# SwiGLU 1 of a macaron decoder layer in two phases: gate and up projections as seven block products on normalised x, hidden rows through DRAM, then one down product in PSUM

## Chip, cores and metric

The kernel is one program for all 8 cores of a Trainium2 chip. The metric is the device time of the slowest core in microseconds (us). A core runs five engines side by side: PE (TensorE, matmuls; its weight loads are listed as PEld), DVE (VectorE), ACT (ScalarE), POOL (GpSimd) and SP (SyncE, which here only issues DMAs).

## What is computed

One layer on x of 1024 tokens by 1024 features, F = 2816 hidden features, float32:

```python
x = x + 0.5 * swiglu(rmsnorm(x, norm_ffn1), w_ffn1_in, w_ffn1_out)   # SwiGLU 1: what is changed
x = x + mixer(rmsnorm(x, norm_mix))       # attention, pooling and short-conv heads
x = x + 0.5 * swiglu(rmsnorm(x, norm_ffn2), w_ffn2_in, w_ffn2_out)   # SwiGLU 2
return rmsnorm(x, norm_final)

def swiglu(h, w_in, w_out):
    gate, up = split(h @ w_in, 2)         # 1024 -> 2 x 2816
    return (silu(gate) * up) @ w_out      # 2816 -> 1024
```

Every core computes SwiGLU 1 and the keys and values for all 1024 tokens (rolled, so that its own 128 stand last), and what follows for its own 128 tokens only.

## The kernel before

**Layout.** Features lie on partitions and tokens along the free dimension: `xt` is x as 8 blocks (index k) of 128 features by 1024 tokens. The hidden features are cut into 22 chunks of 128, two of which are a group (11 groups). A PSUM bank holds 128 x 512 float32, so a chunk of 1024 tokens takes two of the 8 banks.

**Precision.** Every operand of a large matmul is split in two float32r parts: ACT copies the value to the high part (`split_hi`, line 458), DVE subtracts it from the value to get the low part (`split_lo`, `lo_part`, line 789). A block product is then three matmuls (`PASSES`: low x high, high x low, high x high; `product`, line 1258).

**Work of a group.** Four projections (gate and up of two chunks) of 48 matmuls each: 8 blocks k, two halves of the tokens, three passes. Then the down product of the group before: 8 output blocks, two halves, two chunks, three passes, 96 matmuls. That is 288 matmuls of 128 x 128 weights by 512 tokens a group. The norm's factor is put in behind the projections: the gain of the norm is multiplied into x (`xg`), while the factor of a token, 1/rms (`r_rows`), is multiplied into gate and up as DVE reads them from PSUM (`hidden`, line 783). So the first projections need no norm; they start on the first block of x and the first part of the weights (`FIRST_PARTS`), and the sum of squares runs beside them (`sum_rows`, `inverse_rms`, `spread_rms`). The down product of each group is added to `xt` by eight DVE instructions (`update`, line 863).

**Order.** All queues are written out by hand and wait on semaphores. SP loads weights in the order of their use into two raw buffers of 1 MB. On PE the order is: gate and up of group 0, then for each further group its four projections and the down product of the one before, then the last down product, then the projections of the mixer, which begin with the keys (`N_K0`). The mixer, the output projection and SwiGLU 2 follow and are not changed, but for counts of semaphores and for the updates around the hand-over.

Of the kernel before, what the change touches and what calls it, by code (L numbers as in the profile page):

```python
# [27 lines left out]
P = 128  # L28
# [51 lines left out]
X_END = KD * GROUPS  # L80
# [25 lines left out]
def trunk(nc, xt_in, w1_in, w1_out, wm_in, wm_out, w_pool, w2_in, w2_out, vectors, inv_in,  # L106
          key_mask, gain_in, out):
    with ExitStack() as ctx:
# [93 lines left out]
        squares = at(at_h0, "squares", [P, KD, T], F32)  # L202
# [66 lines left out]

        x_loaded = [sem("x_loaded%d" % k) for k in range(KD)]  # L270
# [3 lines left out]
        raw_loaded = (sem("raw_loaded_even"), sem("raw_loaded_odd"))  # L274
        out_w_loaded = [sem("out_w_loaded%d" % i) for i in range(4)]
# [58 lines left out]
        def raw_of(n):  # L334
# [5 lines left out]
            return raw[:, n % 2, 0:KD * width], raw_loaded[n % 2], 16 * ((n + 1) // 2)  # L340

        def first_part(part):

            ks = FIRST_PARTS[part]
            return ks, slice(ks.start * PAIR, ks.stop * PAIR)
# [11 lines left out]
        def _(sp):  # L357
# [22 lines left out]
            def load_x(k):  # L380
                sp.dma_start(xt[:, k, :], xt_in[k * P:(k + 1) * P, :]).then_inc(x_loaded[k], 16)  # L381
# [1305 lines left out]
```

## Time and profile before

| what | value |
|---|---|
| three runs of the kernel | 1010.28, 1010.66, 1032.28 us |
| median, from which changes are counted | 1010.66 us |
| profiled execution: span from first to last instruction, slowest core (core 6) | 1009.1 us |
| spans of the eight cores in it | 1002.9 to 1009.1 us |
| what the runs show beyond the span (1010.66 - 1009.1) | 1.6 us |

The profile is of one execution. The profile of an instruction gives its engine, its line in the kernel, what it wrote and read, and what ended the idle time ahead of it. A PE row of the timeline covers a run of matmuls; as matmuls are pipelined, the time from the start of one row to the start of the next is what such a run costs, and the duration of a single matmul is longer than its share. A float32 matmul (not float32r) leaves two records.

### The profile page before, as it was taken

The page shows a single profiled execution, that of the slowest core. Times are in us where ns is not written, and L with a number is a line of the kernel's source. Part 1 is how long each engine was busy: PE and PEld are TensorE (multiplying, and loading weights), DVE is VectorE, ACT ScalarE, POOL GpSimd, SP SyncE. Part 2 cuts the span into 40 slices and gives each one's busy share as a digit, 9 for nine tenths or more (in the row PEclk, how much of TensorE's full clock was granted, in tenths as well). Part 3 has the DMA queues.
Part 4 walks back from the last instruction along what each step waited for, and adds up shares of the span by engine and source line. Part 5 has one row for each costly group of instructions (what it writes and reads, how often), then busy time and mean ns, then how long its engine had stood idle before and what let it go on. Part 6 is the DMA issues. An engine that isn't in the chain of part 4 may idle for free.

```text
span 1009.1 us, 11310 instructions; the slowest of 8 cores (1002.9 to 1009.1 us)
## 1 busy us (share of the span) xinstructions
PE 986.4 (98%) x4930; PEld 834.2 (83%) x4930; DVE 546.9 (54%) x538; ACT 294.2 (29%) x293; POOL 7.3 (1%) x21
## 2 busy tenths in 40 slices
PE   8999999999999999999999999999999999999886
PEld 6788888888888888888888888888889998769885
DVE  5563633536236254263352633625856785889776
ACT  5431112011102021020201111102444634686654
POOL 0000000000000000000000000000020000000000
PEclk9999999999999999999999999999999999999999
DMA  8221210302102112021030210301202430699991
GB/s 259 76 84 43 84 42 1 126 1 67 59 1 91 35 35 91 1 83 42 1 125 1 84 42 1 110 15 44 84 9 58 152 120 7 217 300 303 295 314 73
DMA packets 65394, 90.13 MB, mean 89 GB/s; under 512 B 1760, under 2 KB 57120, under 8 KB 65344
## 3 DMA queue, kind: packets, MB, share of 16 engines
q1 hardware_dynamic: 64848, 88.41, 28.2%
q8 instruction: 39, 0.64, 0.3%
q0 software_dynamic: 352, 0.73, 0.2%
q10 hardware_dynamic: 144, 0.26, 0.1%
q14 instruction: 11, 0.09, 0.0%
HBM read 88.87 MB, written 0.52 MB: 89 GB/s over the span
## 4 chain that ended last, share of the span: by engine, by line
PE 84%; DMA 8%; DVE 4%; issue 1%; ACT 1%; SPq 1%; ACTq 0%; DVEq 0%
PE ps L1258 80%; DMA raw<-in_w_in 7%; DMA raw<-in_w_out 2%; DVE w_cols L789 1%; PE ps L1421 1%; DVE pt L789 1%; PE ps L1485 0%; SPq L381 0%; PE ps L1423 0%; PE ps L1284 0%; DVE minus_max L1087 0%; PE ps L1506 0%; DVE w_b L789 0%; PE ps L1487 0%; DVE y_parts L783 0%
## 5 line engine op out<-in xcount | busy, mean ns | idle before, releaser
L1258 PE MATMUL ps<-xg,w_a 128*128 128x512 f32 x1248 | 289.1, 390 | 2.2 <-DVE xg L792 2.2
L1258 PEld LDWEIGHTS ps<-xg,w_a 128*128 128x128 f32 x1248 | 233.8, 188 | 51.4 <-DVE xg L792 3.0
L1258 PE MATMUL ps<-xg,w_b 128*128 128x512 f32 x1056 | 245.4, 391 | 2.0 <-DVE w_b L789 2.0
L1258 PEld LDWEIGHTS ps<-xg,w_b 128*128 128x128 f32 x1056 | 199.1, 189 | 44.2 <-DVE w_b L789 2.4
L1258 PE MATMUL ps<-hid,w_o 128*128 128x512 f32 x960 | 219.2, 389 | 0.0
L1258 PEld LDWEIGHTS ps<-hid,w_o 128*128 128x128 f32 x960 | 180.2, 188 | 37.4
L783 DVE TENSOR_TENSOR tmp<-ps,r_rows 128x1024 f32<-128x1024 f32 x44 | 53.9, 1224 | 262.0 <-PE ps L1258 261.9
L863 DVE SCALAR_TENSOR_TENSOR xt<-ps,xt 128x1024 f32<-128x1024 f32 x88 | 106.4, 1221 | 44.0 <-PE ps L1258 44.0
L458 ACT ACTIVATE hid<-tmp 128x1024 fp32r<-128x1024 f32 x22 | 23.3, 1060 | 226.7 <-DVE tmp L783 226.7
L500 ACT ACTIVATE tmp<-tmp 128x1024 f32<-128x1024 f32 x22 | 23.3, 1060 | 188.3 <-DVE tmp L783 188.3
L783 DVE TENSOR_TENSOR tmp<-tmp 128x1024 f32<-128x1024 f32 x44 | 53.9, 1225 | 25.5 <-ACT tmp L500 24.8
L1258 PE MATMUL ps<-w_cols,xg 128*128 128x256 f32 x528 | 67.0, 284 | 0.5 <-DVE xg L792 0.4
L1258 PEld LDWEIGHTS ps<-w_cols,xg 128*128 128x128 f32 x528 | 64.7, 190 | 1.8 <-issue 0.6
L458 ACT ACTIVATE w_o<-raw 128x2048 fp32r<-128x2048 f32 x10 | 19.2, 1919 | 130.5 <-PE ps L1258 130.5
L789 DVE TENSOR_TENSOR w_cols<-raw,w_cols 128x2048 fp32r<-128x2048 f32 x22 | 50.2, 2286 | 4.5 <-ACT w_cols L458 4.4
L458 ACT ACTIVATE w_cols<-raw 128x2048 fp32r<-128x2048 f32 x22 | 41.9, 1915 | 25.6 <-DMA raw<-in_w_in 21.5
L789 DVE TENSOR_TENSOR w_a<-raw,w_a 128x2048 fp32r<-128x2048 f32 (+2 forms) x21 | 43.8, 2083 | 7.8 <-ACT w_a L458 7.7
L458 ACT ACTIVATE w_a<-raw 128x2048 fp32r<-128x2048 f32 (+2 forms) x21 | 36.6, 1744 | 14.1 <-PE ps L1258 7.2
L789 DVE TENSOR_TENSOR hid<-tmp,hid 128x1024 fp32r<-128x1024 f32 x22 | 27.0, 1226 | 25.3 <-ACT hid L458 25.3
L1258 PE MATMUL ps<-w_rows,hid_t 128*128 128x512 f32 x132 | 32.7, 396 | 7.4 <-DVE hid_t L789 7.4
L1258 PEld LDWEIGHTS ps<-w_rows,hid_t 128*128 128x128 f32 x132 | 24.0, 188 | 13.0 <-issue 8.2
L789 DVE TENSOR_TENSOR w_b<-raw,w_b 128x2048 fp32r<-128x2048 f32 x11 | 25.1, 2285 | 5.2 <-ACT w_b L458 5.2
(175 smaller groups left out, 692.8 us busy)
## 6 DMA issues: line engine op xcount, KB each, us to landing
raw<-in_w_in SPq DMA_DIRECT2D x43, 1024.0 KB, 13.1
raw<-in_w_out SPq DMA_DIRECT2D x22, 1024.0 KB, 9.0
raw<-in_wm_in SPq DMA_DIRECT2D x9, 1024.0 KB, 5.7
out_w<-in_wm_out SPq DMA_DIRECT2D x4, 1024.0 KB, 12.7
xt<-in_xt SPq DMA_DIRECT2D x7, 512.0 KB, 12.4
raw<-in_wm_in SPq DMA_DIRECT2D x1, 1056.0 KB, 5.6
xt<-in_xt SPq DMA_DIRECT2D x2, 256.0 KB, 4.4
raw<-in_w_in SPq DMA_DIRECT2D x2, 256.0 KB, 5.7
```

The source lines that it names most:

```text
L458: return act.activation(dst, src, ACT.Copy)
L500: act.activation(tmp[:, 1, :], tmp[:, 0, :], ACT.Sigmoid).then_inc(sigmoid_ready, 1)
L783: return dve.tensor_tensor(out=dst, in0=a, in1=b, op=ALU.mult)
L789: return dve.tensor_tensor(out=dst, in0=value, in1=f32(hi), op=ALU.subtract)
L863: dve.scalar_tensor_tensor(out=xt[:, k, :], in0=unit(k % 4), scalar=0.5, in1=xt[:, k, :], op0=ALU.mult, op1=ALU.add).then_inc(x_updated, 1)
L1258: ins = pe.matmul(dst, w_of(a, k), x_of(b, k), start=first and k == ks[0] and (a, b) == PASSES[0], stop=last and k == ks[-1] and (a, b) == ...
L1421: pe.matmul(near_banks(name)[:, i, :, :], w_a[:, HI, k, feats], xg[:, :, k, OWN - HALO:], start=k == 0, stop=False)
```

## The change

SwiGLU 1 becomes two phases.

**Opening.** x is loaded by halves of its tokens, and every half is normalised before its first matmul: squares on ACT, their sums on PE, root and one Newton step, the factor spread over 128 partitions in bank 7, and `x_norm` on DVE multiplies x by gain and factor in place; then high and low parts are taken (`x_half`). Group 0 is computed in the ordinary way from these (`first_blocks`). Then DVE builds four mixtures of the blocks of x (`x_mixture`).

**Phase 1.** For each of the 20 remaining matrices m (gate and up of groups 1 to 10; m even is gate, m odd is up; weights of 1024 x 256), weights and x are each seen as 2 x 2 blocks (512 input features by 128 output features; 512 input features by 512 tokens). Seven products of blocks take the place of eight. Each is 4 blocks k by three passes, 12 matmuls into one bank. They run in the order P1, P6, P5, P7, P2, P3, P4; P2, P3 and P4 accumulate on the banks of P1, P5 and P7. For every product the block of weights, or a sum of blocks (`form_sums`), is split in two parts (`form_high`, `form_low`) into a ring of 8 slots; DVE adds the products up (`u2_sum`, `c22_begin`, `c22_end`, `c12_sum`, `c21_sum`, `c11_use`, `others_use`). The two hidden chunks of a group are stored to DRAM (`hid_rows`, 1 MB a group).

**Phase 2.** For each half of the output features, all 22 hidden chunks are read back (`load_chunk`: 256 KB of w_out and 512 KB of hidden rows), split, and multiplied; the sum over all of F stays in the 8 banks (`second_chunk`, 24 matmuls a chunk, 44 chunks). x, which the norm has overwritten, is loaded again, and `update` runs once for each k rather than 11 times.

The diff, cut to its core:

```diff
+CHUNKS = F // P
+PH = KD // 2
+FORMS, RING, AHEAD = 7, 8, 5
+P1, P6, P5, P7, P2, P3, P4 = range(FORMS)
+BANK_OF = (0, 1, 2, 3, 0, 2, 3)
+MATS = 2 * (GROUPS - 1)
+DEPTH_B, AHEAD_B = 4, 3
...
         @block.sync
...
+            for k in range(2):
+                load_x(0, k)
             sp.dma_start(vec[:, :], vectors).then_inc(vec_loaded, 16)
-            sp.dma_start(xt[:, 0, 0:BANK], xt_in[0:P, 0:BANK]).then_inc(x_first_loaded, 16)
-            load_first(0)
...
+            for k in range(2, KD):
+                load_x(0, k)
+            load_columns(0, 0)
+            for k in range(KD):
+                load_x(1, k)
+            load_columns(1, 0)
+            for m in range(MATS):
...
+                    sp.wait_ge(form_split, FORMS * (m - 1))
+                load_columns(m, group_of(m))
+                if m >= 2 and m % 2 == 0:
+                    store_hidden(m // 2 - 1)
+            store_hidden(GROUPS - 2)
+            for v in range(DEPTH_B):
+                load_chunk(v)
+            store_hidden(GROUPS - 1)
+            for v in range(DEPTH_B, 2 * CHUNKS):
+                load_chunk(v)
+                if X_AGAIN <= v < X_AGAIN + KD:
+                    load_x_again(v - X_AGAIN)
...
         @block.gpsimd
+            for k in range(1, KD):
+                pool.wait_ge(squared, KD + k + 1)
...
+                pool.tensor_tensor(out=squares[1][:, 0, :], in0=squares[1][:, 0, :],
+                                   in1=squares[1][:, k, :], op=ALU.add).then_inc(squares_added, 1)
...
         @block.scalar
+            for k in range(KD):
+                square_half(0, k)
+            root_step(0, slice(0, NT // 2))
+            first_gate_hi(0)
+            first_gate_hi(1)
+            for k in range(KD):
+                x_part_hi(0, k)
+                square_half(1, k)
+            act.wait_ge(raw_loaded[1], 16)
+            copy(flat(w_b, HI), raw[:, 1, 0:KD * PAIR]).then_inc(first_hi, 1)
...
         @block.vector
+            inverse_rms(0, ps[:, 4:8, 0], slice(0, NT // 2))
+            first_gate_lo(0)
+            first_gate_lo(1)
+            x_half(0)
+            dve.wait_ge(first_hi, 3)
+            lo_part(flat(w_b, LO), raw[:, 1, 0:KD * PAIR], flat(w_b, HI)).then_inc(first_split, 1)
+            inverse_rms(1, column_sums(2, NT // 2), slice(NT // 2, NT))
+            x_half(1)
...
+            for m in range(MATS):
+                for i in range(FORMS):
+                    at_step = FORMS * m + i
+                    if at_step + AHEAD + 1 < FORMS * MATS:
+                        form_sums(at_step + AHEAD + 1)
+                    if i == 0 and m > 0:
+                        c21_sum(m - 1)
+                    if i == 1 and m > 0:
+                        others_use(m - 1)
+                    if i == 2:
+                        u2_sum(m)
+                    if i == 3:
+                        c22_begin(m)
+                    if i == 4:
+                        c22_end(m)
+                    if i == 5:
+                        c11_use(m)
+                    if i == 6:
+                        c12_sum(m)
+                    if at_step + AHEAD < FORMS * MATS:
+                        form_low(at_step + AHEAD)
+                    if m == MATS - 1 and i >= 3:
+                        chunk_low(i - 3)
...
         @block.tensor
+            def strassen_product(m, i):
+                pe.wait_ge(form_split, FORMS * m + i + 1)
...
+                if i == P2:
+                    pe.wait_ge(p1_copied, m + 1)
+                elif i == P3:
+                    pe.wait_ge(c22_summed, 2 * m + 1)
+                elif i == P4:
+                    pe.wait_ge(c22_summed, 2 * m + 2)
...
+                for k in range(PH):
+                    for a, b in PASSES:
+                        ins = pe.matmul(dst, w_forms[:, s % RING, a, k, :], x_forms[i][:, b, k, :],
...
+            def second_chunk(v):
+                g, f = v // CHUNKS, v % CHUNKS
+                pe.wait_ge(chunk_split, 2 * v + 1)
+                pe.wait_ge(chunk_split, 2 * v + 2)
...
+            first_blocks(0, 0)
+            first_blocks(1, 0, {1: back_sums, 4: lambda: spread_rows(1, NT // 2, NT // 2, NORM_BANK)})
+            first_blocks(0, 1)
+            first_blocks(1, 1)
+            for m in range(MATS):
+                for i in range(FORMS):
+                    strassen_product(m, i)
+            for v in range(2 * CHUNKS):
+                second_chunk(v)
```

**Order of PE, before.** Group 1 in SwiGLU 1: the last two projections and the first part of the down product of group 0; the names in brackets are the semaphores waited for.

```order
L1258 MATMUL ps<-xg,w_a 128x512 [waits gate_scaled]
L1258 MATMUL ps<-xg,w_a 128x512 x47
L1258 MATMUL ps<-xg,w_b 128x512 [waits up_scaled]
L1258 MATMUL ps<-xg,w_b 128x512 x47
L1258 MATMUL ps<-hid_76,w_o 128x512 [waits gate_scaled,hidden_split,weights_split]
L1258 MATMUL ps<-hid_76,w_o 128x512 x11
L1258 MATMUL ps<-hid_76,w_o 128x512 [waits up_scaled]
L1258 MATMUL ps<-hid_76,w_o 128x512 x11
```

A projection has one wait for 48 matmuls, a down product one for every 12.

**Order of PE, now.** The products P2, P3, P4 of the first matrix and P1, P6 of the second; `x_form_119`, `120`, `121` are the blocks of x for P2, P3, P4, and `x_form_115`, `116` those for P1, P6.

```order
L1659 MATMUL ps<-x_form_119,w_forms 128x512 [waits p1_copied,form_split]
L1659 MATMUL ps<-x_form_119,w_forms 128x512 x11
L1659 MATMUL ps<-x_form_120,w_forms 128x512 [waits c22_summed,form_split]
L1659 MATMUL ps<-x_form_120,w_forms 128x512 x11
L1659 MATMUL ps<-x_form_121,w_forms 128x512 [waits c22_summed,mixture_split,form_split]
L1659 MATMUL ps<-x_form_121,w_forms 128x512 x11
L1659 MATMUL ps<-x_form_115,w_forms 128x512 [waits hidden_ready,form_split]
L1659 MATMUL ps<-x_form_115,w_forms 128x512 x11
L1659 MATMUL ps<-x_form_116,w_forms 128x512 [waits hidden_ready,form_split]
L1659 MATMUL ps<-x_form_116,w_forms 128x512 x11
```

All products now have 12 matmuls between waits, and P3 and P4 wait for a sum that DVE has to make first (`c22_summed`).

**Order of DVE, now, from the split of the last mixture to `c22_begin` of the first matrix**; the row of `xt<-ps,xt` with `p1_copied` is `u2_sum`, the one with `u2_ready` is `c22_begin`.

```order
L991 TENSOR_TENSOR x_form_121<-xt,x_form_121 128x2048 [waits mixture_hi]
L985 TENSOR_TENSOR xt<-ps,xt 128x512 [waits first_gated,first_ready] x4
L991 TENSOR_TENSOR w_forms<-w_sums,w_forms 128x512 [waits form_hi]
L991 TENSOR_TENSOR w_forms<-raw,w_forms 128x512 [waits form_hi]
L988 TENSOR_TENSOR w_sums<-raw 128x512 [waits raw_loaded_odd]
L1062 TENSOR_TENSOR w_sums<-w_sums,raw 128x512 [waits form_summed]
L988 TENSOR_TENSOR xt<-ps,xt 128x512 [waits p1_copied,products_done]
L991 TENSOR_TENSOR w_forms<-raw,w_forms 128x512 [waits form_hi]
L988 TENSOR_TENSOR xt<-ps,xt 128x512 [waits u2_ready,products_done]
```

Before, DVE had no such instructions: its work for a group was the multiplications of `hidden`, the low parts and eight updates.

## Rows read from the trace of the kernel before

**Rows 1.** The page: busy time by engine, and the granted TensorE clock in 40 slices.

```profile
PE 986.4 (98%) x4930; PEld 834.2 (83%) x4930; DVE 546.9 (54%) x538; ACT 294.2 (29%) x293; POOL 7.3 (1%) x21
PEclk9999999999999999999999999999999999999999
```

**Rows 2.** Timeline of PE: start us, length us, operation, count.

```profile
60.35 11.04 PE L1258 MATMUL ps<-xg,w_a 128*128 128x512 f32 x48
71.23 11.04 PE L1258 MATMUL ps<-xg,w_b 128*128 128x512 f32 x48
...
713.15 21.92 PE L1258 MATMUL ps<-hid,w_b_rows 128*128 128x512 f32 x96
734.91 13.77 PE L1258 MATMUL ps<-xg,w_a 128*128 128x512 f32 x60
```

**Rows 3.** Busy time by stretch: from:to, length, busy us (count), clock, DMA share, GB/s.

```profile
400.00:500.00 100.00, 100.00 (x443) 82.84 (x442) 38.74 (x30) 13.70 (x12) 0.00 (x0) 1.00 0.10 32
```

**Rows 4.** Timeline of the opening, with what ended the idle time.

```profile
5.02 0.75 DVE L792 SCALAR_TENSOR_TENSOR xg<-xt,vec,xg 128x512 fp32r<-128x512 f32 x1 [5.02 <-ACT xg L461]
5.36 0.63 ACT L458 ACTIVATE w_a<-raw 128x512 fp32r<-128x512 f32 x1 [0.47 <-DMA raw<-in_w_in]
6.03 0.69 DVE L789 TENSOR_TENSOR w_a<-raw,w_a 128x512 fp32r<-128x512 f32 x1 [0.25 <-ACT w_a L458]
...
12.35 1.15 ACT L461 ACTIVATE xg<-xt,vec 128x1024 fp32r<-128x1024 f32 x1 [0.75 <-DMA xt<-in_xt]
...
16.35 1.06 ACT L458 ACTIVATE w_a<-raw 128x1024 fp32r<-128x1024 f32 x1 [0.85 <-DMA raw<-in_w_in]
17.44 1.22 DVE L789 TENSOR_TENSOR w_a<-raw,w_a 128x1024 fp32r<-128x1024 f32 x1 [0.62 <-ACT w_a L458]
...
25.26 1.15 ACT L461 ACTIVATE xg<-xt,vec 128x1024 fp32r<-128x1024 f32 x1 [1.49 <-DMA xt<-in_xt]
```

**Rows 5.** Timeline: the second weights land and are split; PE goes on; sums, root, spreading.

```profile
29.52 1.92 ACT L458 ACTIVATE w_b<-raw 128x2048 fp32r<-128x2048 f32 x1 [2.16 <-DMA raw<-in_w_in]
31.47 2.29 DVE L789 TENSOR_TENSOR w_b<-raw,w_b 128x2048 fp32r<-128x2048 f32 x1 [2.60 <-ACT w_b L458]
...
33.82 8.72 PE L1258 MATMUL ps<-xg,w_b 128*128 128x512 f32 x30 [1.99 <-DVE w_b L789]
...
42.38 1.84 PE L1284 MATMUL ps<-ones,tmp 128*128 128x2 f32 x16
...
44.25 0.17 DVE L827 TENSOR_SCALAR ms<-ps 128x8 f32<-128x8 f32 x1 [5.36 <-PE ps L1284]
...
45.54 0.17 DVE L783 TENSOR_TENSOR r_col<-root,newton 128x8 f32<-128x8 f32 x1
46.94 1.04 PE L1291 MATMUL ps<-ident,r_col 128*128 128x128 f32 x8
```

**Rows 6.** Busy time by stretch around the wait at 31.8 us, columns as in rows 3.

```profile
10.00:12.00 2.00, 1.29 (x6) 0.71 (x4) 0.89 (x1) 1.59 (x2) 0.00 (x0) 1.00 0.98 311
...
32.00:33.00 1.00, 0.00 (x0) 0.00 (x0) 1.00 (x1) 1.00 (x2) 0.00 (x0) 1.00 0.06 19
...
36.00:37.00 1.00, 1.00 (x4) 0.81 (x3) 0.90 (x2) 0.52 (x1) 0.00 (x0) 0.50 1.08 377
```

**Rows 7.** Groups by shape: line, engine, operation, count, busy us, mean ns, idle before.

```profile
L863 DVE SCALAR_TENSOR_TENSOR xt<-ps,xt 128x1024 f32<-128x1024 f32 x88 | 106.4, 1221 | 44.0 <-PE ps L1258 44.0
...
L500 ACT ACTIVATE tmp<-tmp 128x1024 f32<-128x1024 f32 x22 | 23.3, 1060 | 188.3 <-DVE tmp L783 188.3
...
L789 DVE TENSOR_TENSOR pt<-ps,pt 128x512 fp32r<-128x512 f32 x16 | 10.2, 680 | 0.6 <-ACT pt L458 0.4
```

**Rows 8.** DMA issues: count, size, and us from issue to landing (median).

```profile
raw<-in_w_out SPq DMA_DIRECT2D x22, 1024.0 KB, 9.0
...
out_x<-x_out SPq DMA_DIRECT2D x1, 256.0 KB, 2.2
```

**Rows 9.** Busy time in a stretch of SwiGLU 2, columns as in rows 3.

```profile
920.00:940.00 20.00, 20.00 (x145) 18.77 (x144) 17.39 (x13) 11.49 (x11) 0.00 (x0) 1.00 1.01 299
```

More of the change, by code:

```diff
@@ L274, in trunk @@
         raw_loaded = (sem("raw_loaded_even"), sem("raw_loaded_odd"))
+        chunk_loaded = [sem("chunk_loaded%d" % i) for i in range(DEPTH_B)]
+        hid_stored = sem("hid_stored")
         out_w_loaded = [sem("out_w_loaded%d" % i) for i in range(4)]
@@ L339, in raw_of, with tokens, x_block @@
             width = VALF if n == N_VF else PAIR
[L340 to L345, printed above, removed]
+            return raw[:, n % 2, 0:KD * width], raw_loaded[n % 2], 16 * (GROUPS + n // 2 + 1)
+        def tokens(half):
+            return slice(half * BANK, (half + 1) * BANK)
+        def x_block(half, k):
+            form = ((P1, P2), (P4, P3))[half][k // PH]
+            return x_forms[form], k % PH
@@ L495, in own_root_step @@
                                bias=ms_part[:, 0:1]).then_inc(root_ready, 1)
-            def hidden(c, chunks=range(2)):
-                for f in chunks:
-                    act.wait_ge(gate_scaled, 2 * c + f + 1)
-                    act.activation(tmp[:, 1, :], tmp[:, 0, :], ACT.Sigmoid).then_inc(sigmoid_ready, 1)
-                    if f == 0 and c > 1:
-                        act.wait_ge(x_psum_ready, KD * (c - 1))
-                    act.wait_ge(hidden_ready, 2 * c + f + 1)
-                    copy(hid[c % 2][:, HI, f, :], tmp[:, 0, :]).then_inc(hidden_hi, 1)
@@ new lines, in first_sigmoids, with mixture_high @@
+            def first_sigmoids(half):
+                for f in range(2):
+                    act.wait_ge(first_ready, 2 * half + 1)
+                    wait(act, first_gated, 2 * half + f - 1)
+                    act.activation(r_rows[:, tokens(f)], ps[:, 2 * half + f, :], ACT.Sigmoid)\
+                        .then_inc(first_sigmoid, 1)
+            def mixture_high(n, i):
+                act.wait_ge(mixture_ready, MIXTURE_AT[i])
+                copy(x_forms[i][:, HI, :, :], x_mixture(i)).then_inc(mixture_hi, 1)
@@ new lines, in x_part_lo, with x_half @@
+            def x_part_lo(half, k):
+                form, j = x_block(half, k)
+                dve.wait_ge(x_hi, KD * half + k + 1)
+                lo_part(form[:, LO, j, :], xt[:, k, tokens(half)], form[:, HI, j, :])\
+                    .then_inc(x_split, 1)
+            def x_half(half):
+                dve.wait_ge(r_bcast_ready, half + 1)
+                x_norm(half, 0)
+                for k in range(KD):
+                    if k + 1 < KD:
+                        x_norm(half, k + 1)
+                    x_part_lo(half, k)
@@ new lines, in _ @@
+            c21_sum(MATS - 1)
+            others_use(MATS - 1)
+            for v in range(2 * CHUNKS):
+                if v == CHUNKS:
+                    for k in range(PH):
+                        update(k)
+                if DEPTH_B <= v + AHEAD_B < 2 * CHUNKS:
+                    chunk_low(v + AHEAD_B)
+                if CHUNKS + 1 < v <= CHUNKS + 1 + PH:
+                    gain_lo(v - CHUNKS - 2, V_MIX)
+                    if v > CHUNKS + 2:
+                        sum_square(v - CHUNKS - 2)
```

741 lines of the change are left out of this document (464 added, 277 removed).

## The prediction

> **What bounds the kernel now.** I read the page first: PE is busy 98% of the span, DVE 54%, ACT 29%, and the granted clock stands at 9 tenths or more in all 40 slices [rows 1]. So the question is how many matmuls PE issues, and where it waits. The timeline of PE gives the price of one: the row of 48 matmuls at 60.35 is followed at 71.23, and the 96 of the last down product go from 713.15 to 734.91, so 10.88/48 and 21.76/96, both 0.2267 us. That holds for projections with one wait for 48 matmuls and for down products with one for every 12 [rows 2]: a wait that is already met costs nothing. The windows show the middle of SwiGLU 1: PE is busy in all of 400 to 500 us, clock 1.00, with DVE at 39% and 32 GB/s of DMA [rows 3]. PE waits only in the opening, while x and the first weights land [rows 4, 5]. SwiGLU 1 has 3168 matmuls, 718.1 us of the 734.91 until the mixer's keys begin; the rest, 16.8 us, is opening. What follows the keys' start (1009.1 - 734.91 = 274.2 us) is not touched.
>
> **Removed from PE.** Gate and up of groups 1 to 10 take 20 x 96 = 1920 matmuls; seven products of 12 for each of 20 matrices make 1680. The down product keeps 1056 (44 chunks of 24), group 0 its 192. 240 matmuls less at 0.2267: **-54.4 us**. The shape stays 128 x 512 and every matmul keeps its own weight load, so I keep the price.
>
> **Added in the opening.** Before, the first projections run on raw x, and PE starts group 1 at 60.35 [rows 2]. Now the first matmul needs a half of x, its norm, and the weights of gate, in this order of bytes: 2.1 MB of x, then 1 MB of weights, then 2.1 MB and 1 MB. Before, the pieces with as many bytes ahead landed at 12.35 (third block of x) and 16.35 (last part of gate's weights), then 25.26 and, for up's weights, 29.52 [rows 4, 5]. I take these times.
> - The norm: last square 0.6 after 12.35, four two-column matmuls (16 records took 1.84, so 8 take 0.9), sums to factor 1.5 (44.25 to 45.71), four transposes 0.5 [rows 5]: 16.1, bounds 15.5 to 18. It lies beside the weights.
> - The weights land at 16.35; ACT 1.06, DVE twice about 1.2 [rows 4]: 19.75. Then `x_norm` twice and one low part, 0.7 + 0.7 + 0.6: PE starts at 21.85. DVE feeds a block every 1.3 us, PE takes 6 x 0.2267 = 1.36 for it. The 48 matmuls end at 32.7, and at 34.5 with a slow clock (below). Up's weights are split by 33.8, as before [rows 5], so they are in time.
> - The second half's norm hangs on this: its sums go out after 6 matmuls of up (36.8), its transposes after 24 (41.4), x_half takes DVE 10.4, to 51.85. PE has 144 matmuls, the sums and transposes (1.4) from 34.5, and would be free for phase 1 at **68.5, +8.1** against 60.35. The sums of squares on POOL have no like row; 0.5 to 2 us for each add leave them hidden, at 3 us they would cost 5.
> - DVE is then late. Until `c22_begin` it has, from 51.85 on, four mixtures and four splits of 2048 elements (2.29 less some 0.07 of overlap, 17.6 in all [rows 5]), 8 instructions of `first_gate` and `first_hidden`, 14 sums and low parts of weights, `u2_sum` and `c22_begin` itself (24 at 0.61, from 680 ns less the overlap, 14.6 [rows 7]), and 3.9 of links and waits for ACT, 1.9 of it ahead of the last mixture's split. P1 is ready about 69.55 (**+1.05**). P3 of the first matrix needs `c22_begin`, which stands on DVE behind the last mixture's split, `first_hidden`, two low parts, two sums, `u2_sum` and a low part: 87.95. PE comes there at 69.55 + 5 x 2.72 = 83.15: **+4.8**. P3 and P4 queue behind it, and all of phase 1 after them. This is the step that I trust least; bounds 0 and 10.
> - The clock. After PE's wait of 1.99 us the clock fell to 0.50, 1.2 GHz, in 36 to 37 us, and 30 matmuls took 8.56 (33.82 to 42.38) instead of 6.80, a loss of 1.8 [rows 5, 6]. Idle pieces of about 1 us at 8 to 13 us left it at 1.00 [rows 6]. I count 1.9 at PE's start (it is in the 34.5) and **+1.9** after the wait at P3; bounds 0 and 1.9 each.
>
> The Trainium skill ("TensorE: Matmul & The Clock Gate", The HAM clock gate) has the throttled state as the default and activity as what lifts it; rows 6 agree (0.50 behind an idle stretch, 1.00 otherwise). By that rule both falls are certain, which is what the sum has; without them it would be 3.7 less.
>
> **Phase 1 in its steady state.** A matrix takes PE 84 x 0.2267 = 19.04. DVE has 17 instructions of 512 elements (4 sums, 7 low parts, 6 sums from PSUM) at 0.61 and one of 1536 at 1.7: 12.1, 64% of the time. ACT has 8 of 512 at 0.56 and sigmoids of about 1.1 a matrix (1060 ns for 1024 elements [rows 7]): 5.6. Nothing goes past one product's 2.72 by more than one step: the worst is the step of `others_use` for a gate, where DVE waits for ACT's copy and sigmoid (2.3) and ends 1.9 late; then `c22_begin` is done 2.4 into its step, and P3 asks for it 3 us later. So 0, with this margin. The hidden store of 1 MB has 24 us until its rows are written anew (a store of 256 KB took 2.2; four times that is 8.8 [rows 8]).
>
> **Phase 2.** A chunk takes PE 24 x 0.2267 = 5.44. DVE has 0.6 + 1.15 for it (and 2.5 of gain and squares for four chunks), ACT 0.6 + 1.06 (and 2.2): under 4.4. DMA brings 0.786 MB, 145 GB/s, for eight chunks 241 GB/s with x loaded again; the same queue moved 299 GB/s in SwiGLU 2 [rows 9]. A load of 1 MB landed in 9.0 [rows 8]; here it has three to four chunks, 16 to 21 us. At the hand-over the first hidden rows can go out when P1 of the last matrix is done, 16.3 us before PE needs them, and take about 9 with both splits. At half of phase 2 `update` frees a pair of banks in 1.15 where PE takes 1.36. So 0. The end has four updates where there were eight; PE did not wait there before, so nothing is gained.
>
> **Sum.** -54.4 + 8.1 + 1.05 + 4.8 + 1.9 = **-38.5 us**. The profiled execution's span becomes 970.6; with the 1.6 us outside the span this is 1010.66 - 38.5 = **972.2 us**. Own range of this case: without late DVE and slow clocks -48, with landings and DVE 5 us worse each -28: 962 to 983.
>
> **Rivals.**
> 1. *Small waits at each matrix.* Seven handshakes a matrix between three engines; if one costs 1 us at each of 20 matrices without a fall of the clock, +20: 992. For it: 12 matmuls leave DVE and ACT only 2.72 us; against it: DVE at 64%, and waits every 12 matmuls were free before. Half of this case lies under 990.4.
> 2. *P3 is late at every matrix (the slow side).* The wait at `c22_begin` that I expect once comes at all 20, because DVE doesn't catch up. A wait of 2 us also brings the slow clock, 1.9 us more [rows 5, 6]: 3.9 x 20 = 78, giving 1050. It decides from 1.9 us a matrix (38.5/20). Against it: DVE has 6.9 us to spare in each matrix and would make up 5 us in the first. The skill's page on the clock gate has this mechanism under "A second HAM failure mode: psum-queue depth-cycling": banks cycled so that PE idles for moments, and a clock that goes up and down.
> 3. *Phase 2 follows DMA.* If loads come one behind another at the 9.0 us a MB of rows 8, a chunk takes 6.7 instead of 5.44: 1.3 x 44 = +56, 1028. Against it: four chunks are in flight, and 299 GB/s in rows 9.
> 4. *Dearer opening.* If x lands 5 us later than before's pieces and PE's wait at P3 doubles, with both clocks: +12 to +15, about 986.
> That it doesn't do what it says can be left out: the order of PE's instructions shows seven times 12 matmuls a matrix.
>
> **Chances.** Forecast 0.79, rival 1 0.10, rival 2 0.03, rival 3 0.04, rival 4 0.04. The likeliest case gives 972.2. The range reaches from 962 (all bounds of the opening at their cheap ends) to 990, which takes in rival 4 and half of rival 1 and leaves about 0.15 outside. A measurement tells about 2% from no change, that is below 990.4 or above 1030.9: faster 0.79 + 0.04 + 0.05 = 0.88; slower 0.03; same 0.09.
>
> **What would show it.** Right: PE's rows of 12 matmuls start every 2.72 us from the second matrix on, and chunks every 5.44; PE's first 128 x 512 matmul near 22 us, a wait near 83 us ahead of P3, with clock 0.50 behind it; phase 1 ends near 457, the keys begin near 696. Wrong: a wait that repeats at each matrix (rivals 1, 2, by its semaphore), DMA as releaser in phase 2 (rival 3), a first matmul after 27 us (rival 4), or a matmul that costs other than 0.2267 with weights and x in their new places.

## The result, and the profile after

The changed kernel takes 985.28 us (median of 4 runs, 984.6 to 985.59) against 1010.66: a ratio of 0.9737, 95% interval 0.9717 to 0.9757, so 26.6 us less (25.4 by the difference of the medians). The forecast had 38.5 less and 972.2 us: the direction and the removed work hold, the gain is 12 to 13 us smaller. The time lies 2 us above the range that the forecast gave for its own case (962 to 983) and next to the price of rival 4 (about 986), but not for rival 4's reasons, as will be seen. The profiled execution took 984.6 us with a span of 982.7 on core 4; 973.2 to 982.7 over the cores. Single times below are those of core 4 where nothing else is said. Runs in which the cores of one die (a chip has two, of four cores each) showed a lower mean clock than the others' are in no ratio; in one experiment too few others were left for one.

The page of the changed kernel: busy time of the two engines, granted clock and DMA rate in 40 slices.

```profile
PE 950.4 (97%) x4746; PEld 804.8 (82%) x4746; DVE 606.6 (62%) x801; ACT 385.0 (39%) x508; POOL 18.1 (2%) x28
...
PEclk7899999999999999999999999999999999999998
...
GB/s 243 100 1 65 65 87 128 43 86 102 70 86 65 107 86 46 126 43 129 232 316 259 179 129 150 155 145 22 94 4 114 141 86 2 304 295 287 308 311 36
```

Against [rows 1], PE has 36.0 us less to do and DVE 60 us more. Before had no slice of the clock below 9 tenths; now two stand at the start and one at the end. PE is still the bound of nearly everything, so the reader has to look for the few places where it waits. Its groups, by line, with the idle time ahead of them:

```profile
L1659 PE MATMUL ps<-x_form,w_forms 128*128 128x512 f32 x1680 | 382.9, 390 | 5.0 <-DVE xt L988 4.2 <-DVE w_forms L991 0.8
...
L1584 PE MATMUL ps<-hid,w_forms 128*128 128x512 f32 x1056 | 241.4, 391 | 2.0 <-DVE xt L988 2.0
```

1680 products wait 5.0 us in all, 1056 down matmuls 2.0. The first of these waits is the one that was forecast. A stretch of phase 1, which answers to [rows 3]:

```profile
300.00:400.00 100.00, 100.00 (x443) 82.81 (x442) 65.36 (x96) 29.85 (x47) 0.00 (x0) 1.00 0.30 94
```

443 matmuls in 100 us as before: the same 0.2267 us for each, though DVE is now busy 65% where it was 39%, and DMA moves 94 GB/s instead of 32.

The opening, to be read beside [rows 4, 5] (timeline of the changed kernel: start, length, engine, operation):

```profile
6.84 2.77 PE L1696 MATMUL ps<-ones,squares 128*128 128x2 f32 x24
...
13.79 4.83 PE L1696 MATMUL ps<-ones,squares 128*128 128x2 f32 x22
18.73 0.16 DVE L1016 TENSOR_SCALAR ms<-ps 128x4 f32<-128x4 f32 x1 [18.73 <-PE ps L1696]
...
20.11 2.36 DVE L991 TENSOR_TENSOR w_a<-raw,w_a 128x1024 fp32r<-128x1024 f32 x2
...
24.67 14.03 PE L1584 MATMUL ps<-x_form,w_a 128*128 128x512 f32 x48 [3.36 <-DVE x_form L991]
...
25.09 0.69 DVE L991 TENSOR_TENSOR x_form<-xt,x_form 128x512 fp32r<-128x512 f32 x1
...
25.44 11.69 POOL L578 TENSOR_TENSOR squares<-squares 128x512 f32<-128x512 f32 x7 [23.51 <-ACT squares L622]
...
26.36 1.12 DVE L991 TENSOR_TENSOR x_form<-xt,x_form 128x512 fp32r<-128x512 f32 x1
...
36.26 3.02 DVE L991 TENSOR_TENSOR w_b<-raw,w_b 128x2048 fp32r<-128x2048 f32 x1 [0.28 <-ACT w_b L602]
...
39.34 1.67 PE L1584 MATMUL ps<-x_form,w_b 128*128 128x512 f32 x6 [0.64 <-DVE w_b L991]
```

Three things are to be seen. The two-column matmuls of the sums of squares cost 0.115 us each at first (2.77/24) and 0.22 later (4.83/22); the windows put the granted clock at 1.00 up to 10 us, 0.58 in the mean of 10 to 12, and 0.50, which is 1.2 GHz, from 12 on. So the mean square is ready at 18.73, and the low parts of gate's weights stand behind it in DVE's order and start at 20.11, although the weights had landed. Then the same subtraction of 128x512 takes DVE 0.69 us until GpSimd starts adding squares, and 1.12 us while it does; up's low part takes 3.02 us instead of the 2.29 of [rows 5]. Third, up starts at 39.34, where the forecast had 34.5.

The first matrix of phase 1, and the clock behind the wait (timeline, then windows with columns as in [rows 3]):

```profile
88.03 0.68 DVE L991 TENSOR_TENSOR w_forms<-w_sums,w_forms 128x512 fp32r<-128x512 f32 x1
...
91.75 0.68 DVE L988 TENSOR_TENSOR xt<-ps,xt 128x512 f32<-128x512 f32 x1
...
92.58 7.59 PE L1659 MATMUL ps<-x_form,w_forms 128*128 128x512 f32 x26 [4.17 <-DVE xt L988]
```

```profile
92.00:94.00 2.00, 1.42 (x4) 1.16 (x4) 2.00 (x4) 0.27 (x1) 0.00 (x0) 0.56 0.39 86
94.00:96.00 2.00, 2.00 (x7) 1.59 (x6) 1.44 (x3) 1.36 (x3) 0.00 (x0) 0.59 0.94 240
96.00:98.00 2.00, 2.00 (x11) 1.63 (x10) 2.00 (x5) 0.62 (x2) 0.00 (x0) 1.00 1.07 398
```

P3 waits 4.17 us for `c22_begin` (forecast 4.8). Behind it the clock is low for 4 us (0.56 and 0.59). From P3 at 92.58 to the end of phase 1 at 461.45 are 368.9 us for 1620 matmuls, 367.3 at 0.2267 and 1.6 for the clock (forecast 1.9).

The hand-over to phase 2 is where a zero of the forecast fails:

```profile
455.06 0.63 ACT L602 ACTIVATE w_forms<-w_sums 128x512 fp32r<-128x512 f32 x1 [7.88 <-DMA hid_raw<-hid_rows]
...
458.79 0.63 ACT L602 ACTIVATE w_forms<-w_sums 128x512 fp32r<-128x512 f32 x1 [2.14 <-DMA hid_raw<-hid_rows]
...
461.45 4.24 PE L1584 MATMUL ps<-hid,w_forms 128*128 128x512 f32 x18
461.54 0.69 DVE L985 TENSOR_TENSOR xt<-ps,xt 128x512 f32<-128x512 f32 x1
461.86 0.63 ACT L602 ACTIVATE w_forms<-w_sums 128x512 fp32r<-128x512 f32 x1 [1.50 <-DMA hid_raw<-hid_rows]
...
463.77 0.63 ACT L602 ACTIVATE w_forms<-w_sums 128x512 fp32r<-128x512 f32 x1 [0.33 <-DMA hid_raw<-hid_rows]
...
465.82 1.22 DVE L991 TENSOR_TENSOR hid<-hid_raw,hid 128x1024 fp32r<-128x1024 f32 x1
466.95 0.68 DVE L988 TENSOR_TENSOR xt<-ps,xt 128x512 f32<-128x512 f32 x1
...
467.69 12.55 PE L1584 MATMUL ps<-hid,w_forms 128*128 128x512 f32 x47 [2.00 <-DVE xt L988]
```

The first chunk's rows are in time, as forecast: PE begins it at 461.45 without a wait. But after 18 matmuls it stands still for C21 (466.95), the sum that `c21_sum` makes. In DVE's order that stands behind the low parts of chunks 0 to 3, the last of them `chunk_low(3)` (465.82). Each of these needs ACT's high part of its chunk, and ACT had waited for the loads ahead of all four (7.88, 2.14, 1.50 and 0.33 us). From 461.45 to the keys at 704.71 are 243.3 us, for 1056 matmuls that need 239.4: 2.0 us of wait and 1.8 of slow clock behind it (0.50 from 468 to 470 us, 0.72 from 470 to 472). Core 0 has none of this, core 7 a wait of 1.27, the mean over the cores is 241.5.

The keys begin at 704.71 instead of 696.4 (+8.3). What follows them takes 278.0 us where the sum had 274.2 (+3.8); over the cores it is 275.5 in the mean, and was 274.4 before. 8.3 + 3.8 is the shortfall of the profiled execution but for 0.3.

### The profile page after: what moved, and what is told of

Same layout as the page of the kernel before. It is cut to its first block, busy times and chain, and to the rows that moved or that the text cites. A ratio compares the mean times of both kernels' runs of the same rounds, so it can differ in the third digit from the quotient of the medians.

```text
span 982.7 us, 11847 instructions; the slowest of 8 cores (973.2 to 982.7 us)
## 1 busy us (share of the span) xinstructions
PE 950.4 (97%) x4746; PEld 804.8 (82%) x4746; DVE 606.6 (62%) x801; ACT 385.0 (39%) x508; POOL 18.1 (2%) x28
## 4 chain that ended last, share of the span: by engine, by line
PE 77%; DMA 10%; DVE 7%; ACT 2%; issue 2%; SPq 2%; ACTq 0%; DVEq 0%
PE ps L1659 37%; PE ps L1584 36%; DMA raw<-in_w_in 7%; DMA raw<-in_w_out 2%; DVE x_form L991 1%; PE ps L1780 1%; SPq L467 1%; DVE xt L1042 1%; DVE xt L1062 1%; PE ps L1696 1%; DMA hid_raw<-hid_rows 1%; DMA xt<-in_xt 1%; ACT x_form L602 1%; DVE w_cols L991 1%; DVE xt L985 1%
## 5 line engine op out<-in xcount | busy, mean ns | idle before, releaser
L1659 PE MATMUL ps<-x_form,w_forms 128*128 128x512 f32 x1680 | 382.9, 390 | 5.0 <-DVE xt L988 4.2
L1659 PEld LDWEIGHTS ps<-x_form,w_forms 128*128 128x128 f32 x1680 | 316.1, 188 | 71.8 <-DVE w_forms L991 5.8
L1584 PE MATMUL ps<-hid,w_forms 128*128 128x512 f32 x1056 | 241.4, 391 | 2.0 <-DVE xt L988 2.0
L1584 PEld LDWEIGHTS ps<-hid,w_forms 128*128 128x128 f32 x1056 | 199.3, 189 | 43.9 <-DVE xt L988 2.4
L602 ACT ACTIVATE w_forms<-w_sums 128x512 fp32r<-128x512 f32 x124 | 75.5, 624 | 198.5 <-DVE w_sums L1062 164.0
L991 DVE TENSOR_TENSOR hid<-hid_raw,hid 128x1024 fp32r<-128x1024 f32 x44 | 53.9, 1225 | 111.4 <-ACT hid L602 111.4
L988 DVE TENSOR_TENSOR xt<-ps,xt 128x512 f32<-128x512 f32 x100 | 68.8, 688 | 62.0 <-PE ps L1659 62.0
L991 DVE TENSOR_TENSOR w_forms<-w_sums,w_forms 128x512 fp32r<-128x512 f32 x124 | 84.6, 683 | 24.5 <-ACT w_forms L602 24.3
L985 DVE TENSOR_TENSOR xt<-xt 128x1536 f32<-128x1536 f32 x20 | 35.1, 1756 | 34.5 <-ACT xt L691 34.4
L1584 PE MATMUL ps<-xg,w_a 128*128 128x512 f32 x192 | 45.3, 392 | 0.0
L1584 PEld LDWEIGHTS ps<-xg,w_a 128*128 128x128 f32 x192 | 35.6, 188 | 7.3
L985 DVE TENSOR_TENSOR xt<-ps,xt 128x512 f32<-128x512 f32 x24 | 16.3, 689 | 28.0 <-ACT xt L686 19.1
## 6 DMA issues: line engine op xcount, KB each, us to landing
xt<-in_xt SPq DMA_DIRECT2D x8, 512.0 KB, 12.1
```

What stands on the lines that cost most here:

```text
L602: return act.activation(dst, src, ACT.Copy)
L985: return dve.tensor_tensor(out=dst, in0=a, in1=b, op=ALU.mult)
L988: return dve.tensor_tensor(out=dst, in0=a, in1=b, op=ALU.add)
L991: return dve.tensor_tensor(out=dst, in0=value, in1=f32(hi), op=ALU.subtract)
L1584: ins = pe.matmul(dst, w_of(a, k), x_of(b, k), start=first and k == ks[0] and (a, b) == PASSES[0], stop=last and k == ks[-1] and (a, b) == ...
L1659: ins = pe.matmul(dst, w_forms[:, s % RING, a, k, :], x_forms[i][:, b, k, :], start=i in (P1, P6, P5, P7) and k == 0 and (a, b) == PASSES[ ...
```

## The experiments

All are set against the kernel before on the same chip. The changed kernel ran again on the chip of the first three edits; the others ran on two further chips and are compared with it by the ratios, each known to 0.15 to 0.3%, so a difference between two of them is known to 2 or 3 us. A "stage" is its mean over the eight cores of the profiled execution. Between executions of the same opening, gate's first matmul comes at 23.9 to 25.0 in this mean.

**The changed kernel again.** 

> The changed kernel again, as the measure of the next three. All theories: 0.974 of the kernel before (985 us). In the trace of the slowest core: first matmul of gate near 24.7 us, group 0's 192 matmuls end near 73.5, P3 of the first matrix starts near 92.6 after 4.2 us idle, phase 1 ends near 461.5, the keys' first matmul near 704.

0.9738 (0.9722 to 0.9754), 985.41 us. Stages: gate's first matmul 24.6; from there to P1 of the first matrix 49.8, the same on each core within 0.1; from P1 to phase 2 387.9; phase 2 241.1; keys at 703.4; from there to the end 275.7.

**Order at the first matrix.**

```
 form_low(4)
-mixture_low(3, P4)
 first_hidden(0)
 first_hidden(1)
+u2_sum(0)
+c22_begin(0)
+form_low(AHEAD)
+mixture_low(3, P4)
```

ACT's copy of P1 (`copy_p1(0)`), which `u2_sum` needs, goes ahead of its high part of P4's mixture in the same way.

> VectorE's and ScalarE's order at the first matrix alone is changed: the 4 products of first_hidden, U2, C22 and P3's low part come ahead of P4's mixture. My theory: the 4.2 us wait at P3 and the 1.7 us of slow clock behind it are only this order; both go, P3 starts at 88.4 in place of 92.6 and the kernel loses 5.9 us (979 us). Rival: the work of VectorE between 74 and 92 us (16 us of instructions) is what is short, in whatever order; then the wait moves to P4 or to P1 of the next matrix (P4's mixture 4 us late) and the time stays within 1 us of the changed kernel (985).

0.9694 (0.968 to 0.9708), 980.33 us: 4.5 us less than the changed kernel by the ratios. Core 2:

```profile
83.77 6.05 PE L1663 MATMUL ps<-x_form,w_forms 128*128 128x512 f32 x26
91.48 6.86 PE L1663 MATMUL ps<-x_form,w_forms 128*128 128x512 f32 x29 [1.66 <-DVE xt L989]
```

P3 has no wait; 1.66 us come back at P4, for `c22_end`, and the clock stays at 1.00. The stage from P1 to phase 2 falls from 387.9 to 383.2. The wait was one of order; of my rival a part is true, as 1.66 us came back one product later. The gain is 4.5 where I had expected 5.9.

**Order at the hand-over.**

```
-if m == MATS - 1 and i >= 3:
-    chunk_low(i - 3)
+if m == MATS - 1 and i >= 5:
+    chunk_low(i - 5)
 c21_sum(MATS - 1)
+chunk_low(2)
 others_use(MATS - 1)
+chunk_low(3)
```

> Only the place of the low parts of chunks 0 to 3 in VectorE's order is changed (behind C11, C12 and C21 of the last matrix). My theory: the hand-over's 2.0 us wait and 1.8 us of slow clock come from C21 standing behind low parts that wait for DMA; the keys begin 3.9 us earlier (700.8) on core 4 and the kernel takes 3 to 4 us less (981.5). Rival: the chunks' rows are what is late, and the wait comes back at chunk 1, 2 or 3: the same 985. Second rival: the slowest core is set by its end (SwiGLU 2's weights by DMA), and 4 us less at the keys give back only 0 to 2 us.

0.9706 (0.969 to 0.9722), 981.84 us, 3.2 less. Core 4:

```profile
462.04 13.31 PE L1586 MATMUL ps<-hid,w_forms 128*128 128x512 f32 x58
462.24 0.69 DVE L988 TENSOR_TENSOR xt<-ps,xt 128x512 f32<-128x512 f32 x1
```

C21 now runs beside the first chunk, PE waits on no core, and phase 2 takes 239.4 on every core (on core 4 462.04 to 701.40), just 1056 x 0.2267. By stage phase 2 is 1.7 us shorter, and phase 1 0.5, as waits of some cores at the last P4 are gone too; the rest of the 3.2 is within the noise of the opening. Neither rival holds.

**Front sums on DVE.**

```
+for k in range(1, KD):
+    dve.wait_ge(squared, k + 1)
+    ...
+    add(squares[0][:, 0, :], squares[0][:, 0, :], squares[0][:, k, :])
-inverse_rms(0, ps[:, 4:8, 0], slice(0, NT // 2))
+inverse_rms(0, column_sums(2, NT // 2), slice(0, NT // 2))
```

> The sums of the first half's squares on VectorE as the squares come, with 4 matmuls of 2 columns in place of 32 on TensorE. My theory: first matmul of gate at 21.9 us instead of 24.7, since the norm is then ready before the weights' low parts (19.75), which is the time that I had forecast; the slow-clock stretch moves with it, and the kernel takes 2.8 us less (982.5). Rival: x is what is late (last square at 13.0) and the slow clock lasts to 30.9 in any case: matmuls moved into the slow clock do half, so only 1.4 us are gained (984).

0.9709 (0.9691 to 0.9727), 981.96 us, 2.9 less. Core 4:

```profile
13.04 0.69 DVE L987 TENSOR_TENSOR squares<-squares 128x512 f32<-128x512 f32 x1 [0.43 <-ACT squares L621]
13.79 1.87 PE L1604 MATMUL ps<-ones,squares 128*128 128x2 f32 x8 [6.75 <-DVE squares L987]
...
17.60 2.36 DVE L990 TENSOR_TENSOR w_a<-raw,w_a 128x1024 fp32r<-128x1024 f32 x2 [0.43 <-ACT w_a L601]
...
22.15 2.47 PE L1589 MATMUL ps<-x_form,w_a 128*128 128x512 f32 x5 [3.81 <-DVE x_form L990]
```

The weights' low parts now wait for the weights, and gate starts at 22.15, as the forecast had it (21.85). The 2.2 us (24.6 to 22.4 in the mean) are still there at the keys (703.4 to 701.2). The 8 two-column records take 1.87 us even so, twice what I had used.

**Additions of squares from GpSimd to DVE; more matmuls ahead of gate; both.**

```
 lo_part(flat(w_b, LO), ...)
+for k in range(1, KD):
+    add(squares[1][:, 0, :], squares[1][:, 0, :], squares[1][:, k, :])
...
+for _ in range(6):
+    pe.matmul(ps[:, 3, 0:P], ident[:, :], ident[:, :], start=True, stop=True)
 spread_rows(0, 0, NT // 2, NORM_BANK)
+for _ in range(12):
+    pe.matmul(ps[:, 3, 0:P], ident[:, :], ident[:, :], start=True, stop=True)
```

The first four added lines are the edit of the additions, which also lets PE's sums of the second half go out three blocks (18 matmuls) of up later; the last four are that of the matmuls.

> GpSimd's 7 additions of squares are VectorE's, behind the low part of up's weights; the sums that follow come three blocks later. Two theories of the opening. One (the forecast's step read literally): VectorE feeds TensorE, and its 1.11 us in place of 0.69 while GpSimd adds costs 2.0 us on every core; up's first matmul comes 12.7 us behind gate's first in place of 14.68, and the kernel takes 2 us less (983.3). The other, mine: both engines end nearly together; on a core whose clock stays at 0.50 for 6 us from gate's first matmul, its 48 matmuls need 14.0 us in any case, and only 0.6 us are gained there, 2 us on a core at 1.00 early; the kernel takes 0.6 to 1.5 us less (984.4). VectorE's 128x512 subtractions should be 0.69 us throughout, up's low part 2.3.

> 18 more matmuls of 128 columns into an unused bank before gate's first matmul (6 behind the sums of squares, 12 behind the transposes). Theory: they keep TensorE busy, and the granted clock is 1.00 earlier than 6 us behind gate's first matmul. But with GpSimd adding beside it VectorE delivers up's low part 14.6 us behind gate's first matmul whatever the clock does, so the kernel's time stays (within 0.5 of 985.4). Rival: the clock alone sets it; then 2 to 3 us are gained. The stretch from gate's first matmul to up's should stay 14.68 us by the first, and fall to about 11.5 us by the rival.

> Both edits together. Mine: neither the clock nor VectorE holds now; gate's 48 matmuls take 11 to 12 us, up's first comes 12 us behind gate's first in place of 14.68, and the kernel takes 2.7 us less (982.7), more than the two edits apart give in sum (0.6 + 0). Rival: the edits add, 0.6 us or 2 us.

GpSimd's work gone: 0.9732 (0.9718 to 0.9747), no difference. All of DVE's subtractions are back at 0.68 us and up's low part at 2.29, so GpSimd beside it was what slowed them. Up comes 13.1 us behind gate instead of 14.7. But the 7 additions take DVE 5.5 us, and P1 then waits 3.54 us instead of 0.82 (core 5) and comes 50.9 us behind gate instead of 49.8:

```profile
33.27 2.29 DVE L984 TENSOR_TENSOR w_b<-raw,w_b 128x2048 fp32r<-128x2048 f32 x1 [1.63 <-ACT w_b L595]
35.48 5.46 DVE L981 TENSOR_TENSOR squares<-squares 128x512 f32<-128x512 f32 x7
...
74.15 15.53 PE L1658 MATMUL ps<-x_form,w_forms 128*128 128x512 f32 x60 [3.54 <-DVE w_forms L984]
```

The clock falls to 0.50 behind this wait (76 to 78 us), and the 60 matmuls take 15.53 us instead of 13.92. Even so P3 starts 18.08 us behind P1 on every core, as in the changed kernel; its own wait is 1.5 to 2.6 us on seven cores instead of 4.2. DVE sets the start of P3, and PE's clock ahead of it costs nothing.

More matmuls: 0.9727 (0.9712 to 0.9741), no difference either. The clock does come up before gate starts (windows of PE, core 4: length, busy and count, granted clock, DMA share, GB/s):

```profile
20.00:22.00 2.00, 2.00 (x11) 0.50 1.00 309
22.00:24.00 2.00, 2.00 (x14) 0.62 1.03 316
24.00:26.00 2.00, 2.00 (x17) 1.00 0.98 333
```

and 48 matmuls take 12.18 us instead of 14.03, yet up waits for its low part to 38.94. On this core P1 comes 49.0 us behind gate instead of 49.8, but only because the added matmuls held gate up: from the moment when DVE first reads the sums of squares (18.31 here, 18.73 in the changed kernel) to P1 it is 55.8 us in both, and 55.7 to 55.8 on every core of the changed kernel and on cores 2 to 7 of this execution. Both together: up comes 11.7 us behind gate, and P1 comes 49.6 us behind it, where it was 49.8. This is the experiment without a ratio; its fastest run, 982.64, is like that of the changed kernel (983.2). I had expected 2.7 us from this pair, and that is a miss: they only moved PE's wait to P1. From the norm to P1 DVE's chain of work is the bound, and what PE's clock does there costs the changed kernel nothing.

**Three edits together**, with `c22_end(0)` also ahead of P4's mixture.

> Three edits together: VectorE's order at the first matrix (now with C22's second part ahead of P4's mixture as well, since the run before showed 1.65 us of the wait back at P4), the chunks' low parts behind C21, and the front sums on VectorE. If they are independent they add: 5.9 + 3.9 + 2.8 = 12.6 us less at the keys' first matmul (mean over the cores 703.4 before, 690.8 now), and 972.8 us in all, the forecast's time. Rival: each core has its own slack, and phase 1 gives part back at waits that were hidden (P4 of later matrices, the second norm): 976 or more.

0.9616 (0.9603 to 0.9629), 972.89 us: 12.3 us below the changed kernel, 38.8 below the one before. This is the fastest of all. Core 4:

```profile
72.33 47.90 PE L1671 MATMUL ps<-x_form,w_forms 128*128 128x512 f32 x210 [0.81 <-DVE w_forms L991]
...
453.26 26.91 PE L1596 MATMUL ps<-hid,w_forms 128*128 128x512 f32 x118
```

By stage: gate's first matmul 2.3 earlier (22.2), P1 to phase 2 380.9 instead of 387.9 on every core (the bare 1680 x 0.2267 is 380.9), phase 2 239.4 instead of 241.1. Together 11.1 at the keys (692.4), where I had expected 12.6, having taken core 4's larger wait at the hand-over for every core's. That the time equals the forecast's 972.2 is partly chance: the forecast had counted the wait at P3 with its clock (6.7), which this version doesn't have, and not the end's 3.8.

**How far DVE's slack goes.**

```
 dve.wait_ge(form_hi, s + 1)
+for _ in range(1 if s >= FORMS else 0):
+    link(lo_part(w_forms[:, s % RING, LO, :, :], ...))
 lo_part(w_forms[:, s % RING, LO, :, :], ...)
```

> From the second matrix on VectorE computes each low part of a weight form twice, with a wait for its own first writing between: 7 more instructions a matrix at about 0.7 to 0.75 us, so 17.2 of the 19.04 us that TensorE needs. By the forecast (6.9 us spare a matrix, phase 1 is bound by TensorE) nothing is lost but the later recovery behind the first matrix: 0 to 3 us over the changed kernel (985 to 988), phase 1 still about 369 us from P3 of the first matrix on. By rival 2 of the forecast (a small lateness of VectorE reaches P3 at every matrix, with the slow clock): 2 to 4 us a matrix, 40 to 75 us more (1025 to 1060).

> The same low parts three times: 14 more instructions, VectorE at 22.3 us a matrix against TensorE's 19.04. Both theories say VectorE is the bound now; without slow clock 19 x 3.3 = 62 us more (1048), with the clock falling at waits of 1 us and more, up to 19 x (3.3 + 1.9) = 99 us more (1084). It tells whether waits spread over a matrix bring the slow clock, as the wait of 4.2 us did and rival 2 assumed.

Twice: 0.975 (0.9727 to 0.9772), 986.31 us. Three times: 1.0324 (1.0306 to 1.0341), 1044.27 us. The windows of both, core 1:

```profile
300.00:400.00 100.00, 100.00 (x442) 82.80 (x442) 91.23 (x136) 29.39 (x48) 0.00 (x0) 1.00 0.27 83
```

```profile
300.00:400.00 100.00, 92.22 (x387) 74.29 (x386) 97.70 (x144) 23.97 (x40) 0.00 (x0) 0.97 0.20 64
```

With DVE at 91% PE doesn't wait once in 100 us. With DVE as the bound 19 matrices cost 59 us, 3.1 each. From 65.36 to 91.23 busy in 100 us, 5.25 matrices, are 4.9 for 7 instructions; 14 would be 9.9, less 3.1: DVE's slack is 6.8 us a matrix. Waits of up to 2.3 us then come six times in 100 us, and the clock stands at 0.97 in the mean. Behind the two longest, 2.32 and 2.30 us, it is 0.50 for about 2 us (318 to 320, 362 to 364); behind the four of 0.25 to 1.33 us it stays at 1.00.

**More DMA in phase 2.**

```
+if v < DEPTH_B + 16:
+    sp.dma_start(extra[v - DEPTH_B][:, :], hid_rows[v * P:(v + 1) * P, :])
```

> 16 more loads of 512 KB, one behind each of chunks 4 to 19 of phase 2, into memory that is free there: 8.4 MB more between 475 and 565 us, where the changed kernel already moves up to 321 GB/s. By the forecast's term for phase 2 (0, DMA is not the bound) there is a margin, and it is finite: 26.6 MB in 115 us become 35 MB, at 311 to 321 GB/s 111 us; chunks lead by at most four (22 us). I expect waits of 0 to 10 us in all, between 500 and 570 us, none behind 580. Rival 3 of the forecast (phase 2 follows DMA): each byte more costs, 8.4 MB at 315 GB/s, 27 us more.

0.9731 (0.9705 to 0.9758), from two runs: no difference in time. Core 2:

```profile
500.00:520.00 20.00, 20.00 (x90) 16.57 (x89) 6.98 (x7) 4.82 (x7) 0.00 (x0) 1.00 1.00 334
...
560.00:580.00 20.00, 20.00 (x90) 16.55 (x89) 10.10 (x11) 8.66 (x11) 0.00 (x0) 1.00 0.99 325
```

The engines of DMA are full for 80 us, and on this core PE stays busy for all of it, as on five others. On cores 0 and 7 it waits once, near the end of the added loads. Core 0 (timeline):

```profile
571.28 0.63 ACT L608 ACTIVATE w_forms<-w_sums 128x512 fp32r<-128x512 f32 x1 [7.55 <-DMA hid_raw<-hid_rows]
...
574.27 25.90 PE L1591 MATMUL ps<-hid,w_forms 128*128 128x512 f32 x113 [1.34 <-DVE hid L998]
```

On core 7 it is 0.99 us at 572.5. DVE waits there for ACT and ACT for the load. In the changed kernel no core waits in this stretch. So 8.4 MB more is about all that fits, and the wait lies where I had expected one, at the low end of 0 to 10 us.

**Eight products instead of seven.**

```
-for k in range(PH):
+for k in (*range(PH), *range(PH)) if i == P1 else range(PH):
```

> P1's 12 matmuls are issued twice in each of the 20 matrices, the second time over the first: Strassen's 7 products take TensorE the time of 8. If TensorE is the bound of phase 1, the 240 matmuls cost what the 240 that the change removed gave back, 240 x 0.2267 = 54.4 us, less what the longer P1 hides of the wait at P3 of the first matrix (2.7): 1037 to 1040. If VectorE, ScalarE or DMA were as near the bound, part of it would be free: 1020 or less.

1.0228 (1.0196 to 1.0261), 1033.67 us in the middle of the three runs of the ratio, 49.5 more than the changed kernel by the ratios. The 240 matmuls are 54.4; the wait at P3 falls from 4.18 to 1.47 us, and the clock stays at 1.00 behind it:

```profile
84.00:88.00 4.00, 4.00 (x19) 1.00 0.00 0
88.00:92.00 4.00, 2.53 (x12) 1.00 0.43 125
92.00:96.00 4.00, 4.00 (x18) 1.00 0.95 314
```

54.4 - 2.7 - 2.3 (the clock's part, below) = 49.4. I had left the clock out.

## Why the prediction was right and wrong

- **Removed from PE, -54.4: right.** Phase 1 without waits takes 380.9 us for 1680 matmuls on every core (three edits together), and 240 more cost what they should (eight products).
- **"The norm ... 16.1 ... It lies beside the weights": this step failed, by 2.8 us on core 4 (2.7 in the mean).** The sums of squares were priced from 16 records that took 1.84 at the full clock [rows 5]; here they ran at 1.2 GHz, at twice that, and over all eight blocks. And the step did not see that DVE's `first_gate_lo` stands behind `inverse_rms`, so the two add instead of lying side by side. r_col came at 20.14 and gate's first matmul at 24.67. Front sums on DVE gave the forecast's start back. (The step's own terms add up to 15.85 and its start of PE to 21.75, 0.3 and 0.1 less than it says.)
- **"DVE feeds a block every 1.3 us" and "0.5 to 2 us for each add leave them hidden": mis-sized, 2.1 us.** GpSimd's adds took 1.67 us each, within the bounds, but they slow DVE, so a block comes every 1.7 us. Gate's start to P1 is 49.8 us; the forecast has 47.7 (21.85 to 69.55). The run without GpSimd's work shows the cause of the slower instructions. Their share of the 2.1 it does not show, since the additions it puts on DVE cost as much.
- **The clock at PE's start, +1.9: there, but it costs nothing.** The run with more matmuls and the one with both edits show it: DVE is the bound until P1, 55.7 to 55.8 us from its first reading of the sums with either clock, and 56.0 with both edits. The forecast's chain ran through PE there.
- **P3 of the first matrix, +4.8, "the step that I trust least": right**, 4.17, and so is its cause, DVE's order behind the last mixture. **The clock behind it, +1.9: right**, 1.6 on core 4. Over the cores 387.9 - 380.9 - 4.2 leaves 2.8: 2.3 if the waits of some cores at P4 of the last matrix are taken off, which went with the order at the hand-over (387.4 there). The forecast called both falls of the clock certain; the one behind the 4.2 us came on all eight cores, but with the other order 1.65 us at P4 passed at 1.00.
- **Steady state 0, rivals 1 and 2: right.** No wait from the second matrix on, and 7 more DVE instructions a matrix are nearly free; DVE's slack is 6.8 us, forecast 6.9. Rival 2's price was not borne out. When DVE did become the bound, a wait of 2.3 us with slow clock behind it came in every second matrix and not in each, and the whole cost 3.1 us a matrix, which is what DVE's own work is too long by; PE's clock adds nothing where PE waits for DVE anyway.
- **Phase 2 and rival 3: right**, with a margin of about 8.4 MB, at which two cores begin to wait.
- **"At the hand-over ... So 0": the other step that failed, and the largest on core 4**, 3.9 us on core 4 and 1.7 to 2.1 in the mean of two executions. The text looked at the first chunk's rows, which were in time, and not at what the low parts of chunks 1 to 3 hold up on DVE. Moving them cost nothing and gave 3.2 us.
- **Rival 4: not what happened**, though its 986 is near the time. Gate's first matmul came at 24.67 and not after 27, the last block of x's first half was squared from 12.98 on, 0.6 later than forecast, and the wait at P3 did not double. That its price fits is chance.
- **"Not touched", the end: +3.8 on core 4, open.** From the keys on core 4 takes 278.0 us; the cores of one execution differ by 4 to 6 us there, of before (271.6 to 276.1) as of the three edits (272.8 to 278.5). The sum took the 274.2 of one core, while the time is that of the slowest. The traces show what goes with it. ACT's waits for the weights of SwiGLU 2 (us in all, times, longest), first on core 4, then on core 0, whose end takes 273.4:

```profile
ACT w_cols L602 <- DMA raw<-in_w_in: 23.8, 15, 2.8
...
ACT w_cols L602 <- DMA raw<-in_w_in: 16.0, 9, 2.8
```

In the changed kernel the four cores with 20 us and more of these waits have the ends of 276.3 to 278.0, the four with 14.7 to 16.6 those of 273.4 to 274.9; in the kernel before the two go together less strictly. No run here changes these loads, so that they cause the long ends is not shown, and why they are later on some cores was not tried.

Of the shortfall on core 4, 2.8 + 2.1 in the opening, -0.5 in phase 1, 3.9 at the hand-over and 3.8 at the end make 12.1.

## What to carry to other kernels

A term of zero needs the same reading as one of 5 us: list every instruction that an added wait holds up on its engine, in order, and ask who waits for each. Here two waits of 2 to 4 us came from DVE's order alone, and reordering gave back 7.7 us by the ratios (4.5 and 3.2) without removing any work. Before speeding up a stretch, find which engine sets its end: a faster clock for PE and an unhindered DVE each gained 1 to 2 us locally and nothing that shows in the whole. And forecast the slowest of eight cores as that: waits that depend on DMA differ from core to core.

## What was not expected of the hardware

- While GpSimd adds 128x512 in SBUF (1.67 us each), DVE's subtraction of the same shape takes 1.12 us instead of 0.69, and one of 128x2048 3.02 instead of 2.29. DVE's `x_norm`, which reads PSUM, stays at 0.73 to 0.74.
- PE was busy with two-column matmuls from 10 to 18 us, and the granted clock was 0.58 in the mean of the first 2 us and 0.50 (1.2 GHz) for the rest; with 18 matmuls of 128 columns behind them (more matmuls ahead of gate, core 4) it was 1.00 from 24 us on. Whether it is the two columns that let it fall was not tried.
- The wait of 4.2 us at the first matrix brought the slow clock on all eight cores of the changed kernel; the 1.65 us in its place with the other order did so on none. In the kernel bound by DVE waits of 1.30 and 1.33 us passed at 1.00 and those of 2.30 and 2.32 did not. What follows such a fall need not cost anything: behind the 3.54 us at P1 the clock was 0.50, and P3 started no later.
